# Differential attention: the order of work across heads, the causal mask and the head's finish

## The chip, the cores and the metric

One Trainium2 chip, all 8 cores, one program on each. Every core takes 2 of the 16 sequences; no core talks to another. The metric is the device time of the slowest core in microseconds.

## What is computed

A decoder layer. The attention half, cut to what matters:

```python
h = x * (1 + scale1) + shift1
proj = h @ w_in
s = einsum('bhcqd,bhckd->bhcqk', q, k)            # 4 heads, 2 components c, d = 64
p = softmax(where(kpos <= qpos, s, min), axis=-1)
a = p[:, :, 0] - lam * p[:, :, 1]
o = rmsnorm(einsum('bhqk,bhke->bhqe', a, v)) * (1 - lam_init)
mix = concatenate([o, sgu(gelu(proj[..., o3:]))]) @ w_o
x = layernorm(ALPHA * x + gate1 * mix)
# then SwiGLU feed-forward with gate2, again a layernorm
```

## The kernel before

Part A (the first 1500 us or so) does the projections, attention and the output projection; part B does the feed-forward. Both run over 8 blocks of 512 query rows, four to a sequence. Block gb has `nkt_of(gb)` = 4, 8, 12 or 16 key tiles of 128. Each engine has its own program and queue, and all are written out in one common order, `order_a` (line 186). For block gb it is: transposes and modulation of x (a1, tt = 0 to 3), output projection and first layernorm of the block before (a4) woven with this block's projections (a2a, a2b_mm) and with their rotations and the gating part (a2b_dep), then attention (a3). `mod` and `modx` are the conditioning matmuls, in blocks 0 and 1 only.

Attention of a block: for each of 4 heads h, for each key tile kt, TensorE (PE) makes the transposed scores of both components (L458, two products of 64 rows that run side by side, one to a bank: banks 0 and 1 for even kt, 2 and 3 for odd). ScalarE turns each into P = exp(0.125 s) (L717, buffers Pt, two per component). On the four diagonal tiles VectorE multiplies 128 columns of P by a 0/1 triangle (L957). PE then adds V'P (L498, banks 4 and 5) and ones'P (L500, banks 6 and 7, the softmax sums). On diagonal tile j only columns from 128 j are made (`q0_of`). The scores of tile kt + 1 are issued ahead of the value products of tile kt, but the first scores of a head come after the last value products of the head before.

The finish of a head is in two parts. `fin1`, after the last tile: ScalarE copies bank 4 and takes Ln of banks 6 and 7 (L683), VectorE copies bank 5 (L930); PE's first value product of the next head waits for all four, and for the exponentials queued behind them on ScalarE. `fin2`, after tile 1 of the next head: ScalarE Exp(-Ln) (L689), VectorE two multiplications (L938) and the combination with lambda (L940), ScalarE the square (L692), PE the sum of squares by an fp32 product into bank 2 (L463, `squares`), ScalarE Ln and Exp (L695, L698), VectorE the product into catT (L944, semaphore catatt). Scores of tile 3 wait for L695, which reads their bank. After head 3 both parts run at once, ahead of the next block's a1: there PE's transposes (L369, banks 6 and 7) stand behind `squares`, and ScalarE's evictions into hT (L612) behind L698.

Of the kernel before, what the change touches and what calls it, by code (L numbers as in the profile page):

```python
# [52 lines left out]
def build(nc, es, table):  # L53
# [191 lines left out]
    def note_dep(gb, tt):  # L245
# [5 lines left out]
            note_dep, lambda gb: None, lambda p: None, lambda p: None,  # L251
# [30 lines left out]
    def tensor_program():  # L282
# [155 lines left out]
        def scores(gb, h, kt):  # L438
            q0 = q0_of(gb, kt)
            sb0 = (kt % 2) * 2  # L440
            for c in range(2):
                lo, hi = c * 64, (c + 1) * 64
                if kt >= 2:
                    pe.wait_ge(sem("Pt"), at("Pt", (gb, h, kt - 2, c)))
                elif h > 0:
                    last = nkt_of(gb) - 2 + kt
                    pe.wait_ge(sem("Pt"), at("Pt", (gb, h - 1, last, c)))
                    if h > 1 and kt == 0 and c == 0:

                        pe.wait_ge(sem("rsum"), at("rsum", (gb, h - 2)))  # L450
                elif kt == 0 and c == 0:
# [4 lines left out]
                    for tt in range(4):  # L456
                        pe.wait_ge(sem("qkTev"), at("qkTev", ("qkT", gb, tt, 1)))
                mm = pe.matmul(banks[sb0 + c][:, q0:512], kT[lo:hi, h, kt * 128:(kt + 1) * 128], qT[lo:hi, h, q0:512],  # L458
                               start=True, stop=True)
                up(mm, "s_mm", (gb, h, kt, c))  # L460

        def squares(gb, h):
            mm = pe.matmul(banks[2][:, :], ones_f[:], fin[h % 2][2][:], start=True, stop=True)  # L463
            mm._wait_ge(sem("sq"), at("sq", (gb, h)))
            up(mm, "sq_mm", (gb, h))

        def a3(gb):
            nkt = nkt_of(gb)
            for h in range(4):
                scores(gb, h, 0)  # L470
                for kt in range(nkt):
                    if kt + 1 < nkt:
                        if h > 0 and kt + 1 == 3:

                            pe.wait_ge(sem("rsum"), at("rsum", (gb, h - 1)))
                        scores(gb, h, kt + 1)
                    q0 = q0_of(gb, kt)
                    if kt == 0:
                        if h > 0:
                            for i in range(4):  # L480
                                pe.wait_ge(sem("fin_ev" if i != 1 else "fin_ev1"),
                                           at("fin_ev" if i != 1 else "fin_ev1", (gb, h - 1, i)))
                        else:

                            pe.wait_ge(sem("catsgu"), at("catsgu", ("sv", gb, 3, 0)))
                            if gb > 0:
                                pe.wait_ge(sem("fin_ev1"), at("fin_ev1", (gb - 1, 3, 1)))
# [4 lines left out]
                    for c in range(2):  # L492
                        if kt - 4 * (gb % 4) >= 0:
                            pe.wait_ge(sem("mask"), at("mask", (gb, h, kt, c)))
                        else:
                            pe.wait_ge(sem("Pt"), at("Pt", (gb, h, kt, c)))
# [6 lines left out]
                    if kt == 1 and h > 0:  # L503
                        pe.wait_ge(sem("Pt"), at("Pt", (gb, h, kt, 0)))
                        squares(gb, h - 1)
            squares(gb, 3)

        def b_tr(blk, tt):
            for half in range(2):
                n = (blk * 4 + tt) * 2 + half  # L510
                bk = 6 + (n + 1) % 2
                if n == 0:

                    pe.wait_ge(sem("fin_ev"), at("fin_ev", (NGB - 1, 3, 3)))
# [19 lines left out]
        order_a(a1, a4, a2a, a2b_mm, a2b_dep, a3, mod, modx, tail)  # L534
# [45 lines left out]
    def scalar_program():  # L580
# [95 lines left out]
        def fin1(gb, h):  # L676
            fs = fin[h % 2]
            act.wait_ge(sem("pv"), at("pv", (gb, h, nkt_of(gb) - 1, 1)))
# [3 lines left out]
            for i, bk, func in ((0, 4, AF.Copy), (2, 6, AF.Ln), (3, 7, AF.Ln)):  # L682
                a = act.activation(out=fs[i][:], in_=banks[bk][:, :], func=func)  # L683
                up(a, "fin_ev", (gb, h, i))

        def fin2(gb, h):
            fs = fin[h % 2]
            for c in range(2):
                a = act.activation(out=fs[2 + c][:], in_=fs[2 + c][:], func=AF.Exp, scale=-1.0)  # L689
                a._wait_ge(sem("fin_ev"), at("fin_ev", (gb, h, 2 + c)))  # L690
                up(a, "rl", (gb, h, c))
            a = act.activation(out=fs[2][:], in_=fs[0][:], func=AF.Square)  # L692
            a._wait_ge(sem("comb"), at("comb", (gb, h)))
            up(a, "sq", (gb, h))
            a = act.activation(out=fs[3][:], in_=banks[2][:, :], func=AF.Ln, scale=1.0 / 128.0, bias=epsc[:, 0:1])  # L695
# [55 lines left out]
        order_a(a1, a4, a2a, a2b_mm, a2b_dep, a3, lambda p: None, modx, tail)  # L751
# [19 lines left out]
    def vector_program():  # L771
# [3 lines left out]
        i = v.tensor_copy(out=tri_b[:], in_=tri_f[:])  # L775
# [148 lines left out]
        def fin1(gb, h):  # L924
            fs = fin[h % 2]
            v.wait_ge(sem("pv"), at("pv", (gb, h, nkt_of(gb) - 1, 1)))
            if (gb, h) != (0, 0) and (gb, h) != (0, 1):
                pgb, ph = (gb, h - 2) if h >= 2 else (gb - 1, h + 2)
                v.wait_ge(sem("comb"), at("comb", (pgb, ph)))
            up(v.tensor_copy(out=fs[1][:], in_=banks[5][:, :]), "fin_ev1", (gb, h, 1))  # L930

        def fin2(gb, h):
            fs = fin[h % 2]
            for c in range(2):
                v.wait_ge(sem("rl"), at("rl", (gb, h, c)))
                if c == 1:
                    v.wait_ge(sem("fin_ev1"), at("fin_ev1", (gb, h, 1)))
                up(v.tensor_tensor(out=fs[c][:], in0=fs[c][:], in1=fs[2 + c][:], op=ALU.mult), "on", (gb, h, c))  # L938
            v.wait_ge(sem("on"), at("on", (gb, h, 1)))
            up(v.scalar_tensor_tensor(out=fs[0][:], in0=fs[1][:], scalar=nlam[:, 0:1], in1=fs[0][:],  # L940
                                      op0=ALU.mult, op1=ALU.add), "comb", (gb, h))
            if gb > 0:
# [6 lines left out]
        def a3(gb):  # L949
            nkt = nkt_of(gb)  # L950
            for h in range(4):
                for kt in range(nkt):
                    q0 = q0_of(gb, kt)
                    if kt - 4 * (gb % 4) >= 0:
                        for c in range(2):
                            p = Pt[c][kt % 2][:, q0:q0 + 128]
                            i = v.tensor_tensor(out=p, in0=p, in1=tri_b[:], op=ALU.mult)  # L957
                            i._wait_ge(sem("Pt"), at("Pt", (gb, h, kt, c)))
                            up(i, "mask", (gb, h, kt, c))
                    if kt == 1 and h > 0:  # L960
                        fin2(gb, h - 1)
                fin1(gb, h)
            fin2(gb, 3)
# [28 lines left out]
        order_a(lambda gb, tt: None, a4, lambda gb: None, a2b_mm, a2b_dep, a3, mod, modx, tail)  # L992
# [49 lines left out]
    def gpsimd_program():  # L1042
# [77 lines left out]
        order_a(nothing, a4, nothing, a2b_mm, nothing, a3, mod, nothing, tail)  # L1120
# [13 lines left out]
    def sync_program():  # L1134
# [93 lines left out]
        order_a(a1, a4, nothing, nothing, nothing, a3, mod, nothing, tail)  # L1228
# [102 lines left out]
```

## Time and profile before

| | us |
|---|---|
| median of 3 runs (lowest, highest) | 2492.3 (2490.36, 2708.71) |
| the profiled execution | 2493.28 |
| its span, slowest core (core 6) | 2492.2 |
| spans of the 8 cores | 2481.9 to 2492.2 |
| PE busy, share of the span | 2121.5, 85% |
| VectorE (DVE) busy | 943.7, 38% |
| ScalarE (ACT) busy | 902.6, 36% |

Busy time of PE counts a product from its start to its modelled end, so overlapping products count once and a slow clock counts as busy. PEclk is the share of full TensorE speed that was granted; its two levels are 1.2 GHz (0.5) and 2.4 GHz (1.0). In a timeline the bracket is the idle time of the engine before the instruction and what ended it; "x4" is four instructions merged into one row.

### The profile page before, as it was taken

The page shows a single profiled execution, that of the slowest core. Times are in us where ns is not written, and L with a number is a line of the kernel's source. Part 1 is how long each engine was busy: PE and PEld are TensorE (multiplying, and loading weights), DVE is VectorE, ACT ScalarE, POOL GpSimd, SP SyncE. Part 2 cuts the span into 40 slices and gives each one's busy share as a digit, 9 for nine tenths or more (in the row PEclk, how much of TensorE's full clock was granted, in tenths as well). Part 3 has the DMA queues.
Part 4 walks back from the last instruction along what each step waited for, and adds up shares of the span by engine and source line. Part 5 has one row for each costly group of instructions (what it writes and reads, how often), then busy time and mean ns, then how long its engine had stood idle before and what let it go on. Part 6 is the DMA issues. An engine that isn't in the chain of part 4 may idle for free.

```text
span 2492.2 us, 28514 instructions; the slowest of 8 cores (2481.9 to 2492.2 us)
## 1 busy us (share of the span) xinstructions
PE 2121.5 (85%) x9352; PEld 923.2 (37%) x9352; DVE 943.7 (38%) x2004; ACT 902.6 (36%) x1773; POOL 103.5 (4%) x165
## 2 busy tenths in 40 slices
PE   3687977887887868778878876999999999999998
PEld 1333423423423324324234223444444444444443
DVE  0133623623511635336126115252534344343524
ACT  0335255265377253562662752121212122121211
POOL 1100000000000000000000201000000000000000
PEclk8676977888888958879888888999999999999999
DMA  9922401101101101101011917420202011111101
GB/s 159 179 34 60 111 0 43 60 1 43 60 1 34 68 1 60 43 34 69 1 43 60 137 33 134 102 93 9 93 9 93 31 71 41 61 51 51 60 26 51
DMA packets 74905, 143.96 MB, mean 58 GB/s; under 512 B 5503, under 2 KB 45313, under 8 KB 74766
## 3 DMA queue, kind: packets, MB, share of 16 engines
q1 hardware_dynamic: 30974, 104.91, 12.1%
q0 software_dynamic: 43792, 37.23, 10.8%
q8 instruction: 84, 1.38, 0.2%
q14 instruction: 55, 0.45, 0.1%
HBM read 145.79 MB, written 33.55 MB: 72 GB/s over the span
## 4 chain that ended last, share of the span: by engine, by line
PE 58%; DVE 16%; ACT 12%; issue 7%; DMA 3%; POOL 2%; DVEq 0%; ACTq 0%; POOLq 0%
PE bank L559 11%; PE bank L554 11%; PE bank L498 6%; PE bank L571 6%; PE bank L410 5%; PE bank L500 5%; PE bank L383 4%; PE bank L458 3%; ACT P L717 3%; PE bank L463 2%; PE bank L434 2%; ACT hT L612 2%; DMA w_in_sb<-w_in 2%; ACT fin L683 2%; DVE fin L938 1%
## 5 line engine op out<-in xcount | busy, mean ns | idle before, releaser
L554 PE MATMUL bank<-h2T,wg_sb 128*128 128x512 bf16 x1408 | 334.3, 380 | 8.0 <-DVE ytmp L841 6.3
L559 PE MATMUL bank<-h2T,wu_sb 128*128 128x512 bf16 x1408 | 333.7, 380 | 6.2 <-DVE gT L1000 6.2
L717 ACT ACTIVATE P<-bank 128x512 bf16<-128x512 f32 (+3 forms) x640 | 300.4, 537 | 100.8 <-PE bank L458 100.7
L498 PE MATMUL bank<-P,V 128*128 128x512 bf16 (+3 forms) x640 | 256.2, 405 | 64.0 <-ACT P L717 39.7
L571 PE MATMUL bank<-wd_sb,gT 128*128 128x512 bf16 x1408 | 308.8, 379 | 0.1
L1000 DVE TENSOR_TENSOR gT<-bank,sg 128x512 bf16<-128x512 f32 x176 | 120.9, 690 | 434.5 <-PE bank L559 434.5
L758 ACT ACTIVATE sg<-bank 128x512 f32<-128x512 f32 x176 | 104.2, 596 | 456.7 <-PE bank L554 440.0
L500 PE MATMUL bank<-P,ones_b 128*128 128x512 bf16 (+3 forms) x640 | 254.6, 403 | 0.0
L410 PE MATMUL bank<-w_in_sb,hT 128*128 128x512 bf16 x1024 | 240.1, 396 | 0.0
L554 PEld LDWEIGHTS bank<-h2T,wg_sb 128*128 128x128 bf16 x1408 | 137.4, 98 | 177.0 <-issue 13.4
L559 PEld LDWEIGHTS bank<-h2T,wu_sb 128*128 128x128 bf16 x1408 | 137.6, 98 | 175.2 <-issue 11.4
L571 PEld LDWEIGHTS bank<-wd_sb,gT 128*128 128x128 bf16 x1408 | 137.5, 98 | 160.3 <-issue 0.8
L957 DVE TENSOR_TENSOR P<-P,tri_b 128x128 bf16<-128x128 bf16 x256 | 54.5, 224 | 305.3 <-ACT P L717 304.0
L383 PE MATMUL bank<-w_o_sb,catT 128*128 128x512 bf16 x512 | 140.4, 437 | 27.1 <-DVE rtmp L881 16.2
L618 ACT ACTIVATE xbuf<-xbuf,small 128x1024 f32<-128x1024 f32 x32 | 39.7, 1240 | 316.2 <-DVE small L858 316.2
L458 PE MATMUL bank<-qT,kT 64*128 64x512 bf16 (+3 forms) x640 | 131.8, 408 | 23.4 <-ACT fin L695 23.4
L410 PEld LDWEIGHTS bank<-w_in_sb,hT 128*128 128x128 bf16 x1024 | 102.9, 101 | 130.4 <-issue 19.1
L498 PEld LDWEIGHTS bank<-P,V 128*128 128x128 bf16 x640 | 65.7, 103 | 200.3 <-issue 175.5
L463 PE MATMUL bank<-fin,ones_f 128*128 128x512 f32 x64 | 55.2, 958 | 79.6 <-ACT fin L692 79.6
L764 ACT ACTIVATE xr<-xr,smallB 128x1024 f32<-128x1024 f32 x32 | 39.7, 1240 | 176.1 <-DVE smallB L1030 176.1
L458 PEld LDWEIGHTS bank<-qT,kT 64*128 64x128 bf16 x640 | 36.0, 95 | 179.0 <-issue 174.6
L737 ACT ACTIVATE h2T<-bank,modT 128x128 bf16<-128x128 f32 x128 | 48.1, 456 | 140.0 <-PE bank L521 140.0
(118 smaller groups left out, 1998.6 us busy)
## 6 DMA issues: line engine op xcount, KB each, us to landing
xbuf<-x SPq DMA_DIRECT2D x64, 512.0 KB, 4.8
y<-xbuf SPq DMA_DIRECT2D x32, 512.0 KB, 2.6
xt<-y SPq DMA_DIRECT2D x32, 512.0 KB, 4.6
xr<-y SPq DMA_DIRECT2D x32, 512.0 KB, 3.5
y<-xr SPq DMA_DIRECT2D x32, 512.0 KB, 2.7
wg_sb<-w_gate POOLq DMA_DIRECT2D x11, 512.0 KB, 25.8
wu_sb<-w_up POOLq DMA_DIRECT2D x11, 512.0 KB, 29.0
wd_sb<-w_down POOLq DMA_DIRECT2D x11, 512.0 KB, 24.6
```

What stands on the lines that cost most here:

```text
L383: mm = pe.matmul(bank[:, :], catT[:, kc, tt * 128:(tt + 1) * 128], w_o[:, kc, half * 512:(half + 1) * 512], start=(kc == 0), stop=(kc == 7))
L410: mm = pe.matmul(bank[:, :], hT[:, kc, tt * 128:(tt + 1) * 128], w_in[:, kc, col0:col0 + 512], start=(kc == 0), stop=(kc == 7))
L458: mm = pe.matmul(banks[sb0 + c][:, q0:512], kT[lo:hi, h, kt * 128:(kt + 1) * 128], qT[lo:hi, h, q0:512], start=True, stop=True)
L463: mm = pe.matmul(banks[2][:, :], ones_f[:], fin[h % 2][2][:], start=True, stop=True)
L498: pe.matmul(banks[4 + c][:, q0:512], V[:, kt, h * 128:(h + 1) * 128], pt[:, q0:512], start=(kt == 0), stop=(kt == nkt - 1))
L500: mm = pe.matmul(banks[6 + c][:, q0:512], ones_b[:], pt[:, q0:512], start=(kt == 0), stop=(kt == nkt - 1))
L554: mm = pe.matmul(banks[bg][:, :], wg[f // 2][:, kc, (f % 2) * 128:(f % 2 + 1) * 128], h2T[:, kc, :], start=(kc == 0), stop=(kc == 7))
L559: mm = pe.matmul(banks[bu][:, :], wu[f // 2][:, kc, (f % 2) * 128:(f % 2 + 1) * 128], h2T[:, kc, :], start=(kc == 0), stop=(kc == 7))
L571: mm = pe.matmul(banks[bk][:, :], gT[:, f, tt * 128:(tt + 1) * 128], wd[f // 2][:, f % 2, half * 512:(half + 1) * 512], start=(f == 0), st ...
L717: a = act.activation(out=Pt[c][pi][:, q0:512], in_=banks[pi * 2 + c][:, q0:512], func=AF.Exp, scale=0.125)
L758: a = act.activation(out=sg[f % 2][:], in_=banks[2 * (f % 2)][:, :], func=AF.Silu)
L1000: i = v.tensor_tensor(out=gT[:, f, :], in0=banks[2 * (f % 2) + 1][:, :], in1=sg[f % 2][:], op=ALU.mult)
```

## The change

Four edits, all in part A.

1. Order across heads. The first scores of head h + 1 are issued ahead of the value products of the last tile of head h.
2. The mask. `tri_b` becomes (tri - 1) * 30000, that is 0 or -30000 in bf16, and on each diagonal tile PE adds it to the 128 diagonal columns of the scores by a product with the identity, one per component. VectorE's L957 goes.
3. The finish in three parts, each at a place of its own in each queue. On ScalarE the two Ln come after tile 0's exponentials of the next head, the two Exp after tile 1's, the Ln and Exp of the norm after tile 3's. `squares` goes to bank 0 and after tile 2's value products; scores of tile 4 (with 4 key tiles: the next head's first scores) wait for the Ln that reads bank 0. Head 3's last part (`on_fin`) moves behind the first two of the next block's four a1 steps; after the last block it comes at once.
4. VectorE evicts both banks 4 and 5 and makes the square; ScalarE's copy and Square go. The next head's value products wait for VectorE's copy (oev) and ScalarE's second Ln (lnl).

```diff
-    def order_a(on_a1, on_a4, on_a2a, on_mm, on_dep, on_a3, on_mod, on_modx, on_tail):
+    def order_a(on_a1, on_a4, on_a2a, on_mm, on_dep, on_a3, on_mod, on_modx, on_fin, on_tail):
         for gb in range(NGB):
             for tt in range(4):
                 on_a1(gb, tt)
+                if gb > 0 and tt == 1:
+                    on_fin(gb - 1)
...
+        on_fin(NGB - 1)
         on_tail()
...
                 if kt >= 2:
                     pe.wait_ge(sem("Pt"), at("Pt", (gb, h, kt - 2, c)))
+                    if h > 0 and kt == 4 and c == 0:
+
+                        pe.wait_ge(sem("rsum"), at("rsum", (gb, h - 1)))
...
+            if kt >= 4 * (gb % 4):
+
+                for c in range(2):
+                    mm = pe.matmul(banks[sb0 + c][:, q0:q0 + 128], ident_b[:], tri_b[:], start=False, stop=True)
+                    up(mm, "s_mm", (gb, h, kt, c))
...
         def a3(gb):
             nkt = nkt_of(gb)
+            scores(gb, 0, 0)
             for h in range(4):
-                scores(gb, h, 0)
                 for kt in range(nkt):
+
                     if kt + 1 < nkt:
-                        if h > 0 and kt + 1 == 3:
-
-                            pe.wait_ge(sem("rsum"), at("rsum", (gb, h - 1)))
                         scores(gb, h, kt + 1)
+                    elif h < 3:
+                        scores(gb, h + 1, 0)
                     q0 = q0_of(gb, kt)
                     if kt == 0:
                         if h > 0:
-                            for i in range(4):
-                                pe.wait_ge(sem("fin_ev" if i != 1 else "fin_ev1"),
-                                           at("fin_ev" if i != 1 else "fin_ev1", (gb, h - 1, i)))
+                            pe.wait_ge(sem("oev"), at("oev", (gb, h - 1, 1)))
+                            pe.wait_ge(sem("lnl"), at("lnl", (gb, h - 1, 1)))
...
-                    if kt == 1 and h > 0:
-                        pe.wait_ge(sem("Pt"), at("Pt", (gb, h, kt, 0)))
+                    if kt == 2 and h > 0:
+
                         squares(gb, h - 1)
+
+        def fin_tail(gb):
             squares(gb, 3)
...
-                    if kt == 1 and h > 0:
-                        fin2(gb, h - 1)
-                fin1(gb, h)
-            fin2(gb, 3)
+
+                    if h > 0 and kt == 0:
+                        fin_ln(gb, h - 1)
+                    if h > 0 and kt == 1:
+                        fin_rl(gb, h - 1)
+                    if h > 0 and kt == 3:
+                        fin_rms(gb, h - 1)
+            fin_ln(gb, 3)
+            fin_rl(gb, 3)
+
+        def fin_tail(gb):
+            fin_rms(gb, 3)
...
+            for c in range(2):
+                i = v.tensor_copy(out=fs[c][:], in_=banks[4 + c][:, :])
+                i._wait_ge(sem("pv"), at("pv", (gb, h, nkt_of(gb) - 1, c)))
+                up(i, "oev", (gb, h, c))
...
+            v.wait_ge(sem("comb"), at("comb", (gb, h)))
+            up(v.tensor_tensor(out=fs[1][:], in0=fs[0][:], in1=fs[0][:], op=ALU.mult), "sq", (gb, h))
```

## Rows read from the trace of the kernel before

**Rows 1.** The page: granted clock in 40 slices (tenths), L498's weight loads.
```profile
PEclk8676977888888958879888888999999999999999
...
L498 PEld LDWEIGHTS bank<-P,V 128*128 128x128 bf16 x640 | 65.7, 103 | 200.3 <-issue 175.5
```

**Rows 2.** Windows, head to head: us, busy of PE, PEld, DVE, ACT, POOL, PEclk, DMA.
```profile
174.52:213.04 38.52, 24.11 (x80) 8.05 (x79) 14.78 (x39) 21.49 (x48) 0.00 (x0) 0.54 0.00 1
...
699.73:786.31 86.58, 72.66 (x294) 22.05 (x295) 15.78 (x40) 60.56 (x120) 0.00 (x0) 0.82 0.00 1
...
sum 496.85, PE 378.76 PEld 116.14 DVE 123.94 ACT 328.28 POOL 0.00; mean PE 47.35 PEld 14.52 DVE 15.49 ACT 41.03 POOL 0.00
```

**Rows 3.** Who waited for whom, PE, 160 to 1490: us, times, longest.
```profile
PE bank L463 <- ACT fin L692: 79.6, 32, 5.2
PE bank L498 <- ACT P L717: 39.7, 42, 1.8
...
PE bank L498 <- DVE P L957: 24.1, 37, 2.1
PE bank L458 <- ACT fin L695: 23.4, 24, 1.0
```

**Rows 4.** Timeline inside a head, 16 key tiles: start, duration, instruction.
```profile
690.12 0.39 PE L458 MATMUL bank<-qT,kT 64*128 64x512 bf16 x2
...
690.44 0.39 PE L498 MATMUL bank<-P,V 128*128 128x512 bf16 x1
...
690.54 1.09 ACT L717 ACTIVATE P<-bank 128x512 bf16<-128x512 f32 x2 [0.21 <-PE bank L458]
...
691.41 0.39 PE L458 MATMUL bank<-qT,kT 64*128 64x512 bf16 x2
```

**Rows 5.** Timeline across a head boundary, 16 key tiles.
```profile
728.36 0.22 PE L498 MATMUL bank<-P,V 128*128 128x128 bf16 x1 [0.16 <-DVE P L957]
...
728.76 0.75 PE L458 MATMUL bank<-qT,kT 64*128 64x512 bf16 x4
728.95 1.57 ACT L683 ACTIVATE fin<-bank 128x512 f32<-128x512 f32 x3 [0.83 <-PE bank L500]
728.97 0.69 DVE L930 COPY fin<-bank 128x512 f32<-128x512 f32 x1 [0.59 <-PE bank L500]
...
731.16 0.59 PE L498 MATMUL bank<-P,V 128*128 128x512 bf16 x1 [1.65 <-ACT P L717]
...
732.30 1.20 ACT L689 ACTIVATE fin<-fin 128x512 f32<-128x512 f32 x2
...
734.84 0.75 DVE L940 SCALAR_TENSOR_TENSOR fin<-fin,nlam,fin 128x512 f32<-128x512 f32 x1
...
736.31 1.12 PE L463 MATMUL bank<-fin,ones_f 128*128 128x512 f32 x2 [1.27 <-ACT fin L692]
737.47 0.69 ACT L695 ACTIVATE fin<-bank,epsc 128x512 f32<-128x512 f32 x1 [1.22 <-PE bank L463]
...
738.41 0.71 PE L458 MATMUL bank<-qT,kT 64*128 64x512 bf16 x2 [0.98 <-ACT fin L695]
...
744.15 0.61 PE L498 MATMUL bank<-P,V 128*128 128x512 bf16 x1
```

**Rows 6.** Windows of that boundary, columns as in rows 2.
```profile
731.14:734.55 3.41, 3.39 (x9) 0.92 (x10) 1.20 (x2) 2.36 (x5) 0.00 (x0) 0.50 0.02 5
...
737.97:744.79 6.82, 6.05 (x16) 1.50 (x17) 0.75 (x1) 4.39 (x10) 0.00 (x0) 0.50 0.00 0
```

**Rows 7.** Timeline of a stage end, block 3 to block 4.
```profile
791.95 2.07 PE L463 MATMUL bank<-fin,ones_f 128*128 128x512 f32 x2 [5.20 <-ACT fin L692]
...
794.06 0.69 ACT L695 ACTIVATE fin<-bank,epsc 128x512 f32<-128x512 f32 x1 [2.16 <-PE bank L463]
...
795.32 5.67 ACT L612 ACTIVATE hT<-bank,modT 128x128 bf16<-128x128 f32 x16
...
801.24 5.54 ACT L612 ACTIVATE hT<-bank,modT 128x128 bf16<-128x128 f32 x15 [0.25 <-PE bank L369]
```

More of the change, by code:

```diff
@@ L447, in scores @@
                     pe.wait_ge(sem("Pt"), at("Pt", (gb, h - 1, last, c)))
-                    if h > 1 and kt == 0 and c == 0:
+                    if h > 1 and nkt_of(gb) == 4 and kt == 0 and c == 0:
                         pe.wait_ge(sem("rsum"), at("rsum", (gb, h - 2)))
@@ L492, in a3 @@
                     for c in range(2):
[L493 to L496, printed above, removed]
+                        pe.wait_ge(sem("Pt"), at("Pt", (gb, h, kt, c)))
                         pt = Pt[c][kt % 2]
@@ L532, in tail @@
             a4(NGB - 1, 3)
-        order_a(a1, a4, a2a, a2b_mm, a2b_dep, a3, mod, modx, tail)
+        order_a(a1, a4, a2a, a2b_mm, a2b_dep, a3, mod, modx, fin_tail, tail)
         def b_ffn(blk):
@@ L681, in fin1, with fin_rl @@
                 act.wait_ge(sem("catatt"), at("catatt", (pgb, ph)))
[L682 to L686, printed above, removed]
+            for c in range(2):
+                a = act.activation(out=fs[2 + c][:], in_=banks[6 + c][:, :], func=AF.Ln)
+                a._wait_ge(sem("pv"), at("pv", (gb, h, nkt_of(gb) - 1, c)))
+                up(a, "lnl", (gb, h, c))
+        def fin_rl(gb, h):
             fs = fin[h % 2]
@@ L689, in fin2, with fin_rms @@
                 a = act.activation(out=fs[2 + c][:], in_=fs[2 + c][:], func=AF.Exp, scale=-1.0)
-                a._wait_ge(sem("fin_ev"), at("fin_ev", (gb, h, 2 + c)))
+                a._wait_ge(sem("lnl"), at("lnl", (gb, h, c)))
                 up(a, "rl", (gb, h, c))
[L692 to L695, printed above, removed]
+        def fin_rms(gb, h):
+            fs = fin[h % 2]
+            a = act.activation(out=fs[3][:], in_=banks[0][:, :], func=AF.Ln, scale=1.0 / 128.0, bias=epsc[:, 0:1])
             a._wait_ge(sem("sq_mm"), at("sq_mm", (gb, h)))
@@ L749, in tail @@
             a4(NGB - 1, 3)
-        order_a(a1, a4, a2a, a2b_mm, a2b_dep, a3, lambda p: None, modx, tail)
+        order_a(a1, a4, a2a, a2b_mm, a2b_dep, a3, lambda p: None, modx, fin_tail, tail)
         def b_ffn(blk):
@@ L774, in vector_program @@
         i._wait_ge(sem("ident"), 16)
-        i = v.tensor_copy(out=tri_b[:], in_=tri_f[:])
+        i = v.tensor_scalar(out=tri_b[:], in0=tri_f[:], scalar1=-1.0, scalar2=30000.0, op0=ALU.add, op1=ALU.mult)
         i._wait_ge(sem("tri"), 16)
@@ L922, in a2b_dep, with fin_comb @@
             up(i, "catsgu", g)
-        def fin1(gb, h):
+        def fin_comb(gb, h):
             fs = fin[h % 2]
-            v.wait_ge(sem("pv"), at("pv", (gb, h, nkt_of(gb) - 1, 1)))
             if (gb, h) != (0, 0) and (gb, h) != (0, 1):
                 pgb, ph = (gb, h - 2) if h >= 2 else (gb - 1, h + 2)
[L929 to L933, printed above, removed]
+                v.wait_ge(sem("catatt"), at("catatt", (pgb, ph)))
             for c in range(2):
[L935 to L938, printed above, removed]
+                i = v.tensor_copy(out=fs[c][:], in_=banks[4 + c][:, :])
+                i._wait_ge(sem("pv"), at("pv", (gb, h, nkt_of(gb) - 1, c)))
+                up(i, "oev", (gb, h, c))
+            v.wait_ge(sem("oev"), at("oev", (gb, h, 1)))
+            for c in range(2):
+                i = v.tensor_tensor(out=fs[c][:], in0=fs[c][:], in1=fs[2 + c][:], op=ALU.mult)
+                i._wait_ge(sem("rl"), at("rl", (gb, h, c)))
+                up(i, "on", (gb, h, c))
             v.wait_ge(sem("on"), at("on", (gb, h, 1)))
@@ L949, in a3, with fin_tail @@
         def a3(gb):
-            nkt = nkt_of(gb)
             for h in range(4):
[L952 to L963, printed above, removed]
+                fin_comb(gb, h)
+                if h < 3:
+                    fin_cat(gb, h)
+        def fin_tail(gb):
+            fin_cat(gb, 3)
         def b_tr(blk, tt):
@@ L990, in tail @@
             a4(NGB - 1, 3)
-        order_a(lambda gb, tt: None, a4, lambda gb: None, a2b_mm, a2b_dep, a3, mod, modx, tail)
+        order_a(lambda gb, tt: None, a4, lambda gb: None, a2b_mm, a2b_dep, a3, mod, modx, fin_tail, tail)
         def b_ffn(blk):
@@ L1118, in tail @@
                 load_d(k)
-        order_a(nothing, a4, nothing, a2b_mm, nothing, a3, mod, nothing, tail)
+        order_a(nothing, a4, nothing, a2b_mm, nothing, a3, mod, nothing, nothing, tail)
         for xi in range(NXB):
@@ L1227, in sync_program @@
         nothing = lambda *a: None
-        order_a(a1, a4, nothing, nothing, nothing, a3, mod, nothing, tail)
+        order_a(a1, a4, nothing, nothing, nothing, a3, mod, nothing, nothing, tail)
         for xi in range(NXB):
```

23 lines of the change are left out of this document (12 added, 11 removed).

## The prediction

> **What bounds the kernel now.** First the page's row of the granted clock: the first half of the span, where attention runs, is granted 0.7 to 0.9 of full speed, the second half (the feed-forward part) all of it [rows 1]. Nothing of the change touches the second half. Next the stage table, taken from head to head: in each window three heads start and end at the same point, the first product of the last key tile. The eight windows sum to 496.85 us, and PE is busy 378.76 of it, at a clock between 0.54 (4 key tiles) and 0.82 (16 key tiles) [rows 2]. So TensorE is the engine that matters, and it loses time in two ways: by waiting and by running at 1.2 GHz. The table of who waited for whom gives the first: 79.6 us before the squares product, 39.7 and 24.1 before value products (for the exponentials and for the mask), 23.4 before scores, 166.8 us in 32 heads [rows 3]. The second is read in the timeline. In the middle of a head one key tile takes 1.29 us (691.41 - 690.12) with no PE wait: 0.32 for the score pair and 0.97 for the four products; VectorE's part is empty and ScalarE needs 0.98 us of it (two exponentials, started 0.49 apart) [rows 4]. Across a head boundary the same work takes far longer. Call T0 the first product of the last key tile, 728.36. The value product of tile 4 of the next head starts at 744.15, 15.8 us later [rows 5]. Its work at full clock is: last tile 0.4, six score pairs 1.9, four groups of products at 0.87 (four times 0.216) 3.5, squares 0.86 (half of the 1.7 us of four passes at 1.2 GHz), 6.7 us. The waits in it are 1.65, 1.27 and 0.98 [rows 5], 3.9 us. The other 5.2 us are the clock, which stands at 0.50 from 731.14 to 734.55 and from 737.97 to 744.79 [rows 6].
>
> **The mask.** Before, a value product on the diagonal waits for VectorE; at the last tile PE idles 0.16 us by its bracket [rows 5], some 0.2 with the gap the pipelined ends hide. After, the mask is two products of 128 columns per diagonal tile, 128 tiles, 256 products, no longer a VectorE step between exponential and value product. The trace has no such product behind a K=64 pair. Nearest row: the four 128-column products of the last tile, 728.36, to the scores at 728.76: 0.10 each [rows 5]. So 0.8 us per head of PE time, 26 us in all; the low end is the bare streaming time 128/2.4 GHz, 0.053 each, 14 us; the high end adds a weight load that hides behind nothing, 103 ns on average in the page's group [rows 1], 0.156 each, 40 us. I take 0.10, the nearest row.
>
> The Trainium skill speaks against this step: "TensorE: Matmul & The Clock Gate", Part 3, "The mechanism", says weights load during a running product only if it uses other rows of the array, and its section on LDWEIGHTS prices 128 columns at 107 ns. By that each mask product would be an estimated 0.16 us, 41 us in all.
>
> **A boundary after, 8 to 16 key tiles, at full clock**, times from T0. The next head's first scores are already issued before the last products (0.32 us moved ahead of T0). PE: last tile to 0.4, second scores to 0.7. ScalarE: the two exponentials of tile 0 at 0.1 and 0.6, the two Ln at 1.07 and 1.55, done at 2.15 (0.49 apart, 0.6 long). VectorE: both copies of 0.69 us, done at 1.8, so they are hidden under the Ln; were the Ln gone, they would hold PE to 1.9. Value product 0 waits for the second Ln: 2.3 (handover 0.14, an estimate; from Ln's end to the scores the rows have 0.25), an idle of 1.6 against 1.65 before. Tile 0 0.87, scores 2 0.32, tile 1 0.87, scores 3 0.32: PE is at 4.7. ScalarE meanwhile: exponentials of tile 1 at 2.03 and 2.51, the reciprocals 3.0 and 3.5 (0.5 apart, 0.7 long), exponential of tile 2 at 4.0, done 4.63: tile 2 starts at 4.8 and ends at 5.65. VectorE behind the reciprocals: two multiplications to 5.1, the combination to 5.95, the square, new on VectorE and in place of ScalarE's 0.63, to 6.74. Squares product at 6.8, idle 1.16; it ends at 7.66. ScalarE's Ln starts 1.16 us after the product's start (737.47 - 736.31), lasts 0.69, and PE follows 0.25 later [rows 5]: scores 4 at 8.9, idle 1.24. Scores 4, tile 3, scores 5: value product 4 starts at 10.4. **At 1.2 GHz throughout** the same order gives: 2.3, tile 0 1.71, scores 0.55, tile 1, scores, tile 2: 8.5; squares 1.7 with Ln 2.11 after its start (794.06 - 791.95 [rows 7]), 0.69 and 0.25: 11.55; scores, tile 3, scores: 14.3. Before, 15.8.
>
> So the waits don't shrink (4.1 us against 3.9). What moves is work: one key tile more stands ahead of the squares, and whether the clock falls in the waits decides most. Between 10.4 and 14.3 no row decides; both idle stretches are slightly shorter and better filled than those after which it fell before. I take the middle, 12.3. The rest of a head period was 86.58/3 - 15.8 = 13.1 in the 16-tile stage [rows 2]; it gets the moved scores 0.3 and the masks 0.8 and loses 0.2 of waiting: 14.0. Period 26.3; with 12 tiles 21.1 and with 8 16.0 (4 and 8 tiles of 1.29 fewer).
>
> **Four key tiles** (clock 0.54 [rows 2]), at 1.2 GHz: value product 0 at 2.3, 1.71; scores 2 and mask 0.5; tile 1 (384 columns) 1.28; scores 3 and mask 0.4; tile 2 0.85: 7.05. Squares now, next scores 2.11 + 0.69 + 0.25 later, 10.1, with mask 0.75: period 10.85. Before 38.52/3 = 12.8.
>
> Sum over 24 boundaries: 6 x (26.3 + 21.1 + 16.0 + 10.85) = 445.5 against 496.85: **-51 us**. First heads have no boundary before them: masks +0.8, wait -0.2, 8 times: **+5 us**.
>
> **Stage ends.** T is the end of the last value product (786.31 + 0.4 = 786.7). Before, squares start at 791.95, ScalarE's first hT eviction at 795.32, T + 8.6, and its last ends at 801.24 + 5.54 = 806.8, T + 20.1 [rows 7]; the 32 evictions set the pace of the transposes. After, transposes need only the second Ln: T + 1.25; evictions from 2.35, sixteen take 5.5, to 7.9. Squares stand behind them on PE, about 6.2 to 8.1 (VectorE's square is done at 4.7, hidden); Ln at 8.3 and Exp to 9.6 (queued behind them on ScalarE: the other sixteen evictions); these end at 15.2, T + 15.2. Gain 4.9 us, seven times: **-34 us**. catatt comes at T + 10.4, 1 us later than before; SP's ada_b loads and the residual loads queued behind its wait in the second block are needed after T + 13. After the last block the finish is followed at once by the tail: 0.4 us earlier at most, taken as nothing.
>
> Sum -51 + 5 - 34 = -80 us. The profiled execution took 2493.28 us (span 2492.2 and 1.1 around it), 1 us above the median 2492.3. **2412 us.**
>
> **Rivals.** (A) The clock falls at each boundary for as long as today. Then 14.3 stands for 12.3 at 18 boundaries: +36, **2448 us**. For: the idle stretches are as long as now; against: they are broken by a whole tile. 0.17. (B) It does not fall there: 10.4, -34, and **2378 us**. For: it rose again after dense products at 734.55, between two waits [rows 6]. 0.17. (C) Each mask product waits for its own weight load, since the scores before it hold the array: 0.156 for 0.10, 14 us more, **2426 us**. Against: the 128-column products of the last tile load weights each and stand 0.10 apart [rows 5]. This is the price by the skill's page cited above. 0.06. (D) The stage-end gain is eaten by the projection stage behind it (VectorE is a few us late there): +34, **2446 us**. Against: everything it waits for shifts too. 0.07. (E) Slower: with waits spread over more of the head, the clock stays at 1.2 GHz beyond the boundaries. A full key tile costs 1.07 us more (2.36 against 1.29); the 32 heads have 192 of them off the diagonal. 75 of them eat the gain, 122 make it 2% slower; all of them give +205, **2617 us**. Against: the middle of a head is dense at full clock [rows 4]. 0.03. Forecast 0.50.
>
> **How the numbers follow.** Range 2368 to 2450: it takes in (A) to (D) at their points and leaves out (E), what of (A) and (D) lies above it and of (B) below it, some 0.2. The likeliest case alone: 2390 to 2430. Within 2% (about what a measurement of this kernel can tell from no change) begins at 2442: most of (A)'s 0.17 and half of (D)'s 0.07, a little of the rest: 0.20. Slower by over 2% 0.02. Faster 0.78.
>
> **What would show it.** Value product 0 about 2.3 us after T0 and waiting for ScalarE's Ln; squares wait for VectorE at 6.8; scores 4 about 2.1 behind; clock of the 16-tile heads above 0.82; mask products 0.10 apart; first hT eviction at T + 2.3, last at T + 15. It is wrong if the clock in the head windows does not rise, if mask products are 0.15 or more apart, or if the gain of the stage ends does not reach the next scores.

## The result and the profile after

The changed kernel takes 2355.7 to 2359.7 us, against 2489.4 to 2492.3 before: ratio 0.9467 (0.9448 to 0.9485), 133 us faster. (Some executions of either kernel, in which the cores of one or both dies show a lower granted clock, are some per cent longer; times, ratios and traces here leave them out.) The forecast had the sign and "faster by over 2%", but said 2412 us and a range down to 2368; the gain was 133 us, not 80.

The page of the changed kernel: PE is busy 52 us less, and the clock of the first half is near full speed; before it was [rows 1].

```profile
span 2356.6 us, 28583 instructions; the slowest of 8 cores (2341.8 to 2356.6 us)
...
PE 2069.3 (88%) x9608; PEld 923.8 (39%) x9608; DVE 929.8 (39%) x1812; ACT 868.9 (37%) x1709; POOL 103.5 (4%) x165
...
PEclk7678989899899888898998979999999999999999
```

Head windows of the changed kernel, same start and end points and columns as [rows 2]: block 0 (4 key tiles), block 3 (16), and the sum of all eight.

```profile
175.63:201.41 25.78, 16.91 (x101) 7.30 (x99) 13.39 (x20) 17.52 (x40) 0.00 (x0) 0.93 0.00 1
...
649.39:722.91 73.52, 64.94 (x318) 22.24 (x317) 14.33 (x21) 57.34 (x114) 0.00 (x0) 0.95 0.00 1
...
sum 400.22, PE 332.46 PEld 119.94 DVE 112.84 ACT 301.82 POOL 0.00; mean PE 41.56 PEld 14.99 DVE 14.10 ACT 37.73 POOL 0.00
```

The sum fell from 496.85 to 400.22 us, at a clock of 0.81 to 1.00 in place of 0.54 to 0.88. Twice the length times (1 - PEclk), added over the eight windows, is the time at 1.2 GHz: about 207 us before, 56 after. PE's idle part (length less PE busy) fell from 118 to 68 us.

Who waited for whom on PE, attention and projections (us in total, times, longest), to [rows 3]:

```profile
PE bank L505 <- ACT fin L691: 40.4, 23, 1.9
...
PE bank L463 <- ACT fin L704: 19.1, 22, 0.9
...
PE bank L474 <- DVE fin L959: 11.0, 10, 4.5
...
PE bank L505 <- ACT P L726: 6.2, 8, 1.7
```

The wait for the square fell from 79.6 (ScalarE) to 11.0 us (VectorE; the waits at the ends of the blocks, up to 5.2 us each before, are part of both sums), the one for the mask is gone, and the value products of tile 0 now wait for the second Ln, 1.8 us a boundary.

A boundary of block 1 that ran at 2.4 GHz throughout, to [rows 5]; T0 is 341.98:

```profile
341.98 0.23 PE L505 MATMUL bank<-P,V 128*128 128x128 bf16 x1
...
342.08 1.08 ACT L726 ACTIVATE P<-bank 128x512 bf16<-128x512 f32 x2 [0.37 <-PE bank L463]
...
342.31 1.29 DVE L947 COPY fin<-bank 128x512 f32<-128x512 f32 x2 [4.10 <-PE bank L507]
...
343.06 1.09 ACT L691 ACTIVATE fin<-bank 128x512 f32<-128x512 f32 x2
...
344.50 0.38 PE L505 MATMUL bank<-P,V 128*128 128x512 bf16 x1 [1.80 <-ACT fin L691]
...
344.97 1.19 ACT L698 ACTIVATE fin<-fin 128x512 f32<-128x512 f32 x2
...
347.92 0.69 DVE L959 TENSOR_TENSOR fin<-fin 128x512 f32<-128x512 f32 x1
...
348.67 1.12 PE L474 MATMUL bank<-fin,ones_f 128*128 128x512 f32 x2 [0.56 <-DVE fin L959]
349.83 0.69 ACT L704 ACTIVATE fin<-bank,epsc 128x512 f32<-128x512 f32 x1 [1.57 <-PE bank L474]
...
350.67 0.50 PE L463 MATMUL bank<-qT,kT 64*128 64x512 bf16 x2 [0.87 <-ACT fin L704]
...
352.57 0.38 PE L505 MATMUL bank<-P,V 128*128 128x512 bf16 x1
```

Value product 0 starts at T0 + 2.5, squares at 6.7, scores 4 at 8.7, value product 4 at 10.6.

In block 3 (16 tiles) the first boundary had no spell at 1.2 GHz in its head window and the next had one, from 677.39 to 680.80, to [rows 6]:

```profile
649.39:673.51 24.12, 20.88 (x109) 7.24 (x107) 4.78 (x7) 19.09 (x38) 0.00 (x0) 1.00 0.00 1
673.51:698.37 24.86, 22.19 (x108) 7.56 (x107) 4.78 (x7) 19.09 (x38) 0.00 (x0) 0.93 0.00 1
...
677.39:680.80 3.41, 3.41 (x9) 0.86 (x10) 2.54 (x4) 2.34 (x5) 0.00 (x0) 0.50 0.00 0
680.80:697.80 17.00, 16.13 (x83) 5.74 (x82) 0.75 (x1) 12.65 (x26) 0.00 (x0) 1.00 0.00 1
```

The two head periods differ by 0.74 us: that is all this spell costs, though products that take 3.41 us at 1.2 GHz take 1.7 at 2.4. In the second period the value products of tiles 1 and 2 run at half speed, and squares start at T0 + 7.55 with no wait, because the square had been ready since 6.6. So slow products used up a wait that stood there anyway. The two 8-tile windows give the same price: 41.02 us at a clock of 1.00 and 43.20 at 0.88, which is 2.2 us for 10.4 us at 1.2 GHz, 0.21 us each.

The end of block 3, to [rows 7]; its last value product ends at 723.3 (T):

```profile
723.22 1.09 ACT L691 ACTIVATE fin<-bank 128x512 f32<-128x512 f32 x2 [0.28 <-PE bank L507]
...
725.24 5.70 ACT L621 ACTIVATE hT<-bank,modT 128x128 bf16<-128x128 f32 x16
...
728.88 1.92 PE L474 MATMUL bank<-fin,ones_f 128*128 128x512 f32 x2
...
730.84 0.69 ACT L704 ACTIVATE fin<-bank,epsc 128x512 f32<-128x512 f32 x1
...
732.09 5.33 ACT L621 ACTIVATE hT<-bank,modT 128x128 bf16<-128x128 f32 x15
...
735.74 1.49 PE L385 MATMUL bank<-w_o_sb,catT 128*128 128x512 bf16 x3
```

The last eviction ends at 737.4, T + 14.1, where it was T + 20.1; the output projection starts at T + 12.4 instead of T + 18.5 (805.2 in the timeline of the kernel before).

Where the 135.6 us between the two profiled spans went (starts of scores and value products in the two timelines):

| part | before | after | difference | forecast |
|---|---|---|---|---|
| 18 boundary windows, 8 to 16 tiles | 420.7 | 347.9 | -72.8 | -40.3 |
| 6 boundary windows, 4 tiles | 76.1 | 52.3 | -23.8 | -11.0 |
| first scores to last tile of head 0, 8 times | 114.1 | 118.9 | +4.8 | +5 |
| end of a block to the next scores, 7 times | 698.2 | 655.9 | -42.3 | -34 |
| last block to the feed-forward | 51.7 | 50.5 | -1.2 | 0 |
| feed-forward | 961.1 | 961.1 | 0 | 0 |

### The profile page after: what moved, and what is told of

Same layout as the page of the kernel before. It is cut to its first block, busy times and chain, and to the rows that moved or that the text cites. A ratio compares the mean times of both kernels' runs of the same rounds, so it can differ in the third digit from the quotient of the medians.

```text
span 2356.6 us, 28583 instructions; the slowest of 8 cores (2341.8 to 2356.6 us)
## 1 busy us (share of the span) xinstructions
PE 2069.3 (88%) x9608; PEld 923.8 (39%) x9608; DVE 929.8 (39%) x1812; ACT 868.9 (37%) x1709; POOL 103.5 (4%) x165
## 4 chain that ended last, share of the span: by engine, by line
PE 60%; DVE 17%; ACT 9%; issue 7%; DMA 4%; POOL 2%; DVEq 0%; ACTq 0%; POOLq 0%
PE bank L568 12%; PE bank L563 11%; PE bank L505 6%; PE bank L580 6%; PE bank L507 5%; PE bank L412 4%; PE bank L463 4%; PE bank L385 3%; ACT hT L621 2%; DMA w_in_sb<-w_in 2%; PE bank L436 2%; DVE small L868 2%; DVE xbuf L863 2%; ACT fin L691 1%; DMA kT<-ada_w 1%
## 5 line engine op out<-in xcount | busy, mean ns | idle before, releaser
L726 ACT ACTIVATE P<-bank 128x512 bf16<-128x512 f32 (+3 forms) x640 | 306.6, 535 | 116.4 <-PE bank L463 66.3
L505 PE MATMUL bank<-P,V 128*128 128x512 bf16 (+3 forms) x640 | 237.6, 379 | 46.6 <-ACT fin L691 40.4
L507 PE MATMUL bank<-P,ones_b 128*128 128x512 bf16 (+3 forms) x640 | 236.8, 377 | 0.0
L947 DVE COPY fin<-bank 128x512 f32<-128x512 f32 x64 | 41.2, 685 | 294.0 <-PE bank L507 294.0
L463 PE MATMUL bank<-qT,kT 64*128 64x512 bf16 (+3 forms) x640 | 126.0, 385 | 19.1 <-ACT fin L704 19.1
L385 PEld LDWEIGHTS bank<-w_o_sb,catT 128*128 128x128 bf16 x512 | 56.0, 112 | 112.3 <-issue 74.2
```

The lines of the kernel that those rows point to most:

```text
L385: mm = pe.matmul(bank[:, :], catT[:, kc, tt * 128:(tt + 1) * 128], w_o[:, kc, half * 512:(half + 1) * 512], start=(kc == 0), stop=(kc == 7))
L505: pe.matmul(banks[4 + c][:, q0:512], V[:, kt, h * 128:(h + 1) * 128], pt[:, q0:512], start=(kt == 0), stop=(kt == nkt - 1))
L507: mm = pe.matmul(banks[6 + c][:, q0:512], ones_b[:], pt[:, q0:512], start=(kt == 0), stop=(kt == nkt - 1))
L726: a = act.activation(out=Pt[c][pi][:, q0:512], in_=banks[pi * 2 + c][:, q0:512], func=AF.Exp, scale=0.125)
```

## The experiments

Two theories of the missing 55 us. **Clock**: a boundary loses mostly by the spells at 1.2 GHz that its waits bring on, and the new order has fewer. **Order**: the waits themselves shrank more than worked out, and the clock merely follows. In the table, "heads" is the sum of eight head windows taken from the second exponential of the last tile (ScalarE's records are complete in every trace, some matmul records are missing), on one core of each trace; "at 1.2" is worked from their clock column as above, to within some 4 us. The ratio is to the kernel before.

| run | ratio (95%) | lowest us | heads | at 1.2 | PE idle in them |
|---|---|---|---|---|---|
| before | 1 | 2489.4 | 495.3 | 204 | 117 |
| changed kernel | 0.9467 (0.9448 to 0.9485) | 2355.7 | 401.5 | 57 | 68 |
| e1_mask_dve | 0.9395 (0.9325 to 0.9465) | 2345.2 | 396.1 | 65 | 72 |
| e2_not_ahead | 0.9527 (0.9444 to 0.9611) | 2370.8 | 409.2 | 68 | 77 |
| e3_fin_at_once | 0.9608 (0.9549 to 0.9668) | 2399.5 | 399.1 | 47 | 74 |
| e4_act_copy | 0.9605 (0.9523 to 0.9686) | 2391.1 | 413.1 | 67 | 76 |
| e5_squares_early | 0.9749 (0.9732 to 0.9766) | 2426.6 | 471.9 | 154 | 96 |
| e6_mask_twice | 0.9515 (0.9499 to 0.953) | 2367.8 | 405.7 | 39 | 68 |
| e7_before_fill | 0.9827 (0.9806 to 0.9848) | 2449.3 | 454.2 | 8 | 90 |
| e8_after_fill | 0.9445 (0.9426 to 0.9465) | 2350.7 | 390.5 | 1 | 38 |
| g4_before_parts | 0.9707 (0.9599 to 0.9815) | 2405.3 | 404.2 | 47 | 80 |
| g1_by_component | 0.944 (0.9358 to 0.9523) | 2347.1 | 391.8 | 39 | 73 |
| g2_squares_late | 0.9307 (0.9275 to 0.9338) | 2315.7 | 356.4 | 31 | 44 |
| g3_late_fill | 0.934 (0.9194 to 0.9485) | 2316.1 | 353.7 | 21 | 35 |

### e7_before_fill: work that nothing needs, in the waits of the kernel before

```diff
+                if kt == 1 and h > 0:
+                    for _ in range(3):
+                        pe.matmul(banks[sb0 + c][:, q0:512], kT[lo:hi, h, kt * 128:(kt + 1) * 128], qT[lo:hi, h, q0:512],
+                                  start=True, stop=True)
...
+                        for _ in range(4):
+                            pe.matmul(banks[2][:, :], ones_b[:], qT[:, h, :], start=True, stop=True)
                         squares(gb, h - 1)
+                        for _ in range(4):
+                            pe.matmul(banks[3][:, :], ones_b[:], qT[:, h, :], start=True, stop=True)
```

> The kernel before with products that nothing needs placed in PE's three waits of each of the 24 boundaries: scores of tile 1 made four times (6 more products, 1.3 us), 4 products of 512 columns into the free bank ahead of the squares and 4 behind them. All waits for other engines stay. If the clock is what the boundaries lose by, the time at 1.2 GHz in the head windows (206 us of 497) falls below 60 us and the kernel becomes faster by 40 to 70 us in spite of 14 products more per boundary, 2420 to 2450. If it is waits and order alone, nothing shrinks and the products that overhang make it 0 to 20 us slower.

Head windows (block 3, and the sum) of the kernel before, then of this one (core 4); columns as in [rows 2]:

```profile
699.22:785.80 86.58, 72.66 (x297) 22.05 (x296) 15.78 (x39) 60.56 (x121) 0.00 (x0) 0.82 0.00 1
...
sum 495.33, PE 378.04 PEld 115.37 DVE 123.21 ACT 328.24 POOL 0.00; mean PE 47.25 PEld 14.42 DVE 15.40 ACT 41.03 POOL 0.00
```

```profile
678.37:758.96 80.59, 69.65 (x333) 24.24 (x338) 15.78 (x39) 60.59 (x121) 0.00 (x0) 0.98 0.00 1
...
sum 454.18, PE 364.57 PEld 134.30 DVE 123.24 ACT 328.34 POOL 0.00; mean PE 45.57 PEld 16.79 DVE 15.40 ACT 41.04 POOL 0.00
```

Fourteen products more at every boundary, and the kernel is 1.7%, some 41 us, faster: 1.2 GHz is gone from the head windows (204 to 8 us) and they are 41 us shorter. This shows the clock theory's mechanism, with its size at the low end: the spells were worth at least 41 us of the kernel before, 0.21 us for each of the 196 at 1.2 GHz. How much more they were worth is not shown, since the added products may themselves hold something up. The new order leaves 57 us at 1.2 GHz, 147 less than before; at this rate that is some 31 of the 94 us that the head windows lost, an estimate at the low end. The rest is the order's.

### g4_before_parts: the finish in three parts alone

```diff
-                    if kt == 1 and h > 0:
-                        pe.wait_ge(sem("Pt"), at("Pt", (gb, h, kt, 0)))
+                    if kt == 2 and h > 0:
                         squares(gb, h - 1)
...
                     if kt == 1 and h > 0:
                         fin2(gb, h - 1)
+                    if kt == 2 and h > 0:
+                        fin_sq(gb, h - 1)
+                    if kt == 3 and h > 0:
+                        fin_rms(gb, h - 1)
```

`fin2` keeps the two Exp on ScalarE and ends with the combination on VectorE; `squares` writes bank 0.

> The kernel before with one edit alone: the finish in three parts (square after tile 2's exponentials, squares product after tile 2's value products into bank 0, Ln and Exp after tile 3's exponentials). Mask, evictions, the order of scores across heads and the end of a block stay as before. Undone in the changed kernel this edit costs 72 us. If it acts by itself through the clock, this kernel gains 40 to 70 us, 2420 to 2450. If the clock is kept up only when the first wait is shortened too (scores ahead, two Ln in place of three evictions), the first wait still makes it fall and the gain is the order's alone, 10 to 30 us, 2460 to 2480.

```profile
663.46:737.40 73.94, 63.43 (x297) 20.79 (x296) 15.79 (x39) 60.30 (x121) 0.00 (x0) 0.98 0.00 1
...
sum 404.18, PE 324.06 PEld 109.44 DVE 122.25 ACT 323.93 POOL 0.00; mean PE 40.51 PEld 13.68 DVE 15.28 ACT 40.49 POOL 0.00
```

(Core 0.) The head windows fall from 495.3 to 404.2 us; the whole change brings 94 there, this edit alone 91. The runs are 2405.3, 2424.3 and 2425.5 us, where the lowest of the kernel before is 2490.7; only the lowest is below 2420, the best that the expectation had. 1.2 GHz falls from 204 to 47 us. A boundary of this kernel, from T0 = 688.47, beside [rows 5]:

```profile
688.47 0.22 PE L497 MATMUL bank<-P,V 128*128 128x128 bf16 x1 [0.16 <-DVE P L970]
...
691.27 0.38 PE L497 MATMUL bank<-P,V 128*128 128x512 bf16 x1 [1.65 <-ACT P L721]
...
693.45 1.14 ACT L721 ACTIVATE P<-bank 128x512 bf16<-128x512 f32 x2
...
694.25 0.38 PE L497 MATMUL bank<-P,V 128*128 128x512 bf16 x1 [0.28 <-ACT P L721]
...
696.42 1.13 PE L465 MATMUL bank<-fin,ones_f 128*128 128x512 f32 x2 [1.09 <-ACT fin L693]
...
700.14 0.39 PE L497 MATMUL bank<-P,V 128*128 128x512 bf16 x1
```

The first wait is as it was, and squares start at T0 + 7.95, exactly as before (736.31 - 728.36). But one key tile more is done by then, and value product 4 starts at T0 + 11.7 instead of 15.8. The edit does this in two queues. In ScalarE's, tile 2's exponentials had stood behind the square and the norm's Ln and Exp, so PE could not have taken tile 2 any sooner:

```profile
738.19 0.63 ACT L698 ACTIVATE fin<-fin 128x512 f32<-128x512 f32 x1
...
738.72 2.04 ACT L717 ACTIVATE P<-bank 128x512 bf16<-128x512 f32 x4
```

Now they stand ahead of the square (693.45), and on PE tile 2's products stand ahead of the squares product. No run moves one of the two alone.

### e5_squares_early: the same edit undone in the changed kernel

```diff
-                    if h > 0 and kt == 4 and c == 0:
+                    if h > 0 and kt == 3 and c == 0:
                         pe.wait_ge(sem("rsum"), at("rsum", (gb, h - 1)))
...
-                    if kt == 2 and h > 0:
+                    if kt == 1 and h > 0:
                         squares(gb, h - 1)
...
-                    if h > 0 and kt == 3:
+                    if h > 0 and kt == 1:
                         fin_rms(gb, h - 1)
```

`squares` writes bank 2 again. The square stays on VectorE, so of ScalarE's queue only the norm's Ln and Exp go back ahead of tile 2's exponentials.

> The changed kernel with the squares product after tile 1's value products into bank 2, the norm's Ln and Exp after tile 1's exponentials and scores of tile 3 waiting for them, as before. One key tile of PE work (1.2 us) less ahead of the squares: if its wait grows by that and nothing else, +1.2 us at 24 boundaries, 29 us, 2388. If the clock is the larger part, it falls twice per boundary as in the kernel before, the 2.4 GHz share in the head windows drops to about 0.8, and the time is 2400 to 2430.

```profile
674.45:757.58 83.13, 71.41 (x320) 22.92 (x319) 14.33 (x21) 57.24 (x116) 0.00 (x0) 0.86 0.00 1
...
sum 471.87, PE 375.80 PEld 124.31 DVE 114.18 ACT 301.60 POOL 0.00; mean PE 46.97 PEld 15.54 DVE 14.27 ACT 37.70 POOL 0.00
```

Against the changed kernel, by the same end points:

```profile
648.85:722.67 73.82, 65.24 (x320) 22.32 (x318) 14.33 (x21) 57.37 (x116) 0.00 (x0) 0.95 0.00 1
...
sum 401.54, PE 333.78 PEld 119.87 DVE 112.58 ACT 301.96 POOL 0.00; mean PE 41.72 PEld 14.98 DVE 14.07 ACT 37.75 POOL 0.00
```

+70 us in the head windows. Of these 28 are idle time of PE (68 to 96) and the other 42 are busy time, the same products at 1.2 GHz (57 to 154 us). This says where the time stands, not what each theory is worth: slow products also use up waits, as above, and at the rate of e7_before_fill the 97 us more at 1.2 GHz would be some 20, the low end again. Both theories hold; the split between them is not shown. It is 70 here and 91 in g4_before_parts, since the edits don't simply add up.

### e6_mask_twice and e1_mask_dve: the mask's price

```diff
+                    pe.matmul(banks[sb0 + c][:, q0:q0 + 128], ident_b[:], tri_b[:], start=False, stop=False)
                     mm = pe.matmul(banks[sb0 + c][:, q0:q0 + 128], ident_b[:], tri_b[:], start=False, stop=True)
```

> The changed kernel with each mask product issued twice (256 products more; the masked entries go to -60000 and still give 0). At 0.055 us each the time grows by 14 us to 2373; at the 0.10 us of the prediction by 26 us to 2384; with an exposed weight load by 40 us to 2398.

Its median is 2372.8, 14.7 us above the changed kernel's (2358.1), 0.057 us for each of 256 products; by the lowest runs and by the ratios it is 12 us, 0.047 each. In e1_mask_dve `tri_b` is 0 or 1 again, L957's multiplication is back on VectorE and the value products on the diagonal wait for it:

> The changed kernel with the mask back on VectorE; its other three edits stay. The trace of the changed kernel has 0.055 us per mask product, 14 us in all, while the last value product no longer waits 0.2 to 0.3 us in each of 32 heads (8 us). By waits and work alone the mask is a loss of about 6 us, so this kernel would be at 2352 us. If the added products matter through the clock (they fill the wait ahead of the boundary), the 2.4 GHz share in the head windows falls below the 0.9 to 1.0 of the changed kernel and the time is 2370 to 2390.

Runs of 2345.2 to 2349.6, some 10 us faster than the changed kernel, though the two intervals meet at 0.9465. So the mask as a product most likely costs time here; it doesn't help through the clock, whose head windows stay as they were (57 and 65 us at 1.2 GHz). That theory of it fell.

### e2_not_ahead, e4_act_copy, e3_fin_at_once: the other edits, one undone in each

```diff
-            scores(gb, 0, 0)
             for h in range(4):
+                scores(gb, h, 0)
...
-                    elif h < 3:
-                        scores(gb, h + 1, 0)
```

> The changed kernel with the next head's first scores issued after the last value products, as before. The scores themselves cost 0.32 us wherever they stand. By waits: the exponentials of tile 0 start 0.4 us later in 24 boundaries and push both Ln behind them, +10 to +15 us, 2370. If it is the clock that the order saves, the first wait of a boundary grows from 1.8 to 2.4 us and the clock falls at nearly all 24 boundaries: at 0.8 us a fall, some 10 more, 2380.

Lowest runs 2370.8 and 2372.4, head windows +8 us: the waits' version, with hardly more time at 1.2 GHz (68 against 57 us).

In e4_act_copy ScalarE copies bank 4 ahead of the two Ln and makes the square after tile 2's exponentials, VectorE copies bank 5 alone.

> The changed kernel with bank 4's copy and the square on ScalarE. Each boundary gets 0.49 us more on ScalarE ahead of the two Ln that PE waits for, and a handover to and from ScalarE for the square: +0.5 to +0.9 us at 24 boundaries, 12 to 22 us, 2370 to 2380. A rival: VectorE's second copy (0.69 us each, one behind the other) was as late as the Ln, so moving one off gives back half: +5 us, 2364.

Lowest 2391.1, +33 us, more than either. The head windows give 12 of it (0.5 us a boundary, as expected). The other 20 lie at the ends of the blocks, which neither version had counted: there ScalarE's hT evictions queue behind a square that waits 1.7 us for VectorE's combination, and after block 3 the first of them starts at T + 4.7 where it was T + 1.9.

In e3_fin_at_once `on_fin(gb)` stands right behind `on_a3(gb)`.

> The changed kernel with head 3's norm step at once at the end of the attention of a block, ahead of the next block's transposes. Head windows unchanged. The stretch between two blocks should go back from about 90 to 95 us, seven times: +34 to +43 us, 2393 to 2402. If instead the gain between the blocks came from the two Ln standing first and free of the copy, the time stays within 10 us of 2358.

2399.5 to 2400.5, +42 us: all of the gain at the block ends comes from the later place of the norm step.

### e8_after_fill: filling the waits of the changed kernel

The edit is that of e7_before_fill, with 6, 4 and 3 products.

> The changed kernel with the same kind of products in its waits (6, 4 and 3 at a boundary). 55 us of its 400 in the head windows still run at 1.2 GHz. If these are lost for the most part, the time falls by 10 to 20 us to 2340 to 2350; if the falls are soaked up by the wait for the square, which is there anyway, it stays at 2358, or grows by up to 10 where the products overhang.

The head windows lose 1.2 GHz altogether (1 us) and 11 us of length, but the runs come out at 2350.7 to 2357.6, and the ratios' intervals overlap. Between the head windows this trace is 5.6 us longer (774.2 against 768.6) at about the same clock; why was not tried. So what is left of the clock in the boundaries is worth little.

### g1, g2, g3: towards a better kernel

All three build on e1_mask_dve. g1_by_component:

```diff
+                        if kt == 0 and h > 0:
+                            pe.wait_ge(sem("oev"), at("oev", (gb, h - 1, c)))
+                            pe.wait_ge(sem("lnl"), at("lnl", (gb, h - 1, c)))
```

> The kernel with the mask on VectorE (2347 us) and one more edit: the value products of tile 0 wait for the copy and the Ln of their own component only, so the first two start about 0.5 us earlier. By waits: -0.4 to -0.6 us at 24 boundaries, 10 to 14 us, 2335. If the clock rules, the first wait of 1.8 us becomes 1.3 and a second of 0.1, the falls behind it get fewer and the gain is 15 to 25 us, 2325 to 2330.

Runs of 2347.1 to 2356.6, no gain; both versions of the expectation failed. The head windows shrank by 4 us: the wait for the Ln fell (34.2 to 19.3 us over the trace) and the one for the square grew (11.1 to 19.1). g2_squares_late adds:

```diff
+                    if kt == 4 and h > 0:
+                        pe.wait_ge(sem("Pt"), at("Pt", (gb, h, kt, 0)))
+                        squares(gb, h - 1)
...
-                    if h > 0 and kt == 3:
+                    if h > 0 and kt == (3 if nkt == 4 else 5):
                         fin_rms(gb, h - 1)
```

Blocks of 4 key tiles keep their order; in the others the scores of tile 6 wait for L704's Ln.

> The kernel before this one with the squares product two tiles later in the blocks of 8 to 16 key tiles, ahead of tile 4's value products, and its Ln behind tile 5's exponentials. The wait for the square goes in 18 boundaries and the one for the Ln shrinks from 0.9 to 0.4 us. By waits alone 0.5 to 1.5 us each, 9 to 27 us, 2310 to 2325. If ScalarE's Ln and Exp, now between the exponentials of tiles 5 and 6, hold back tile 6 instead, no gain: 2335.

```profile
636.28:701.81 65.53, 61.37 (x297) 20.07 (x296) 19.55 (x45) 56.85 (x115) 0.00 (x0) 1.00 0.00 1
...
sum 356.36, PE 311.89 PEld 104.15 DVE 149.46 ACT 297.46 POOL 0.00; mean PE 38.99 PEld 13.02 DVE 18.68 ACT 37.18 POOL 0.00
```

Lowest 2315.7, ratio 0.9307 (0.9275 to 0.9338): 1.7% faster than the changed kernel and the best one here, 31 us below g1_by_component by the lowest runs, where the expectation had up to 27. A 16-tile head takes 21.8 us (65.53/3) against 24.5. What PE still waits for in its attention:

```profile
PE bank L507 <- DVE P L985: 21.1, 24, 2.6
PE bank L507 <- ACT fin L693: 20.3, 17, 1.2
```

g3_late_fill makes tile 1's scores three times in the first wait.

> The kernel before this one with the scores of tile 1 made three times (4 products more, 0.86 us) in the first wait of each boundary. What time is left at 1.2 GHz in the head windows goes to nearly nothing. If each fall still costs 0.7 us, and some 15 are left, -10 us; if the falls are hidden behind what is waited for anyway, no change within 5 us.

Runs of 2316.1 to 2344.3, with an interval (0.9194 to 0.9485) that takes in g2_squares_late: no change that this run can tell. The head windows are 2.7 us shorter.

## Why the prediction was right in direction and too small

- **What bounds it**: right. PE's waits and its clock in the head boundaries, and the evictions' queue at the block ends, were where all of the time came from; the feed-forward part didn't move (961.1 us in both).
- **The boundary at full clock**: right within 0.3 us at each station. Forecast 2.3, 6.8, 8.9 and 10.4 for value product 0, squares, scores 4 and value product 4; measured 2.5, 6.7, 8.7 and 10.6. PE's waits there are 1.80, 0.56 and 0.87, 3.2 us against the 4.1 forecast: tile 2 ended some 0.3 us later than worked out, the square and the Ln came 0.1 to 0.2 sooner, and the brackets leave out the ends of products in flight. "So the waits don't shrink" did not hold over the windows: PE's idle part fell from 118 to 68 us, 2.1 a boundary. The comparison set waits at 2.4 GHz against waits before that slow products had shortened.
- **"I take the middle, 12.3"**: the step that failed, and the largest. It adds 1.9 us to each boundary for the clock, halfway between none and 1.2 GHz throughout (3.9 us for about 7.8 at 1.2 GHz, 0.5 us for each). Both factors were too large. The 18 boundaries of 8 to 16 tiles hold 43 us at 1.2 GHz, 2.4 each and not 3.9, and each of these costs 0.21 us and not 0.5, since the wait for the square takes up most of what the slow products lose. So the clock costs about 0.5 us a boundary. Of the 32.5 us missing in the 18 boundaries the mask is 6.5 and about 26 are this, 1.4 each. Rival (B) was nearest; it gave 2378. But it is not what happened: the clock still fell in five of these six windows, only cheaply.
- **"Four key tiles, at 1.2 GHz"**: failed in the same way. The clock was read from the kernel before (0.54) and carried over; after, these windows ran at 0.93 and 0.81. Period 8.7 us (52.3/6) where 10.85 stood, 13 us in all, 2 of them the mask.
- **The mask, "I take 0.10"**: mis-sized. Measured 0.055 us a product in the trace and 0.047 to 0.057 by e6_mask_twice, at the low end of its bounds: 12 us too dear over 256. The Trainium skill ("TensorE: Matmul & The Clock Gate", Part 3, "The mechanism") would have it dearer still, as the identity's weights use the rows of the scores in flight. The trace disagrees: in the rows below, a full-width tile with its mask pair takes 1.40 us from scores to scores against 1.29 without, though the mask products' weight loads last 0.10 us each (0.095 to 0.118 over all 256). The measurement decides; the loads were hidden.

```profile
668.53 0.39 PE L463 MATMUL bank<-qT,kT 64*128 64x512 bf16 x2
...
668.85 0.11 PEld L470 LDWEIGHTS bank<-tri_b,ident_b 128*128 128x128 bf16 x2 [0.23 <-issue]
668.85 0.28 PE L470 MATMUL bank<-tri_b,ident_b 128*128 128x128 bf16 x2
...
669.93 0.34 PE L463 MATMUL bank<-qT,kT 64*128 64x384 bf16 x2
```

- **Stage ends**: mechanism right, size 34 for 42. At T + 14.1 the last eviction was 1.1 us earlier than worked out: evictions began at T + 1.9, not 2.35, and squares at 5.6, not 6.2, since the transposes ahead of them ran at 2.4 GHz; ScalarE went from the sixteenth eviction straight into the Ln, with no wait.
- **First heads and the tail**: +4.8 for +5, -1.2 for 0.
- **The rivals**: (A), (C), (D) and (E) did not come. The range ended 10 us above the result, since its low end was set by (B), which carried the mask's middle price and a stage end of 4.9 us. These two terms were off by 12 and 8 us.

## What to carry to other kernels

When a small product waits for a long chain on other engines, put one more tile of independent work ahead of it, in every queue that feeds this tile, before anything else is optimised: here that alone brought 91 us where the whole change brought 94. A wait is dear twice where TensorE's clock falls after it; but where another wait follows, slow products first use that up: a spell of 3.41 us cost 0.74 and not 1.7. So price clock and waits together, and don't carry the clock of the old order over to the new one.

## What the runs showed of the hardware

- Fourteen products per boundary that nothing needs made a kernel some 41 us faster (ratio 0.9827, 0.9806 to 0.9848), with 8 us at 1.2 GHz left of 204 in the head windows.
- A 128-column product with fresh weights behind a pair of 64-row products costs 0.047 to 0.057 us of PE time, though each weight load takes 0.10.
- Where the head windows had already little time at 1.2 GHz, the same filling brought nothing that the interval can tell (0.9445 against 0.9467).
